# The last trio's small gate-up weights and its down weights loaded in halves of the contraction, in a mixture-of-experts block on one core

## The chip, the cores and the metric

The kernel runs on one core of a Trainium2 chip. The metric is the device time of one execution in microseconds (us), the median of several runs; a profiled execution gives the trace that is read below.

## What is computed

The block is one decoder layer on 256 tokens of width 1024: a mixer (a causal convolution and an attention, merged by gates), and behind it a mixture of experts. Only the experts matter here. Each of 256 tokens takes 8 of 64 experts, each expert is a gated product of inner width 256, and the weighted sum over the experts is added to the residual stream:

```
t = h.reshape(T, D)                       # T = 256 tokens, D = 1024
gu = jnp.einsum('cd,edf->cef', tc, w_experts_gate_up)      # 64 experts, (1024, 512) each
act = jax.nn.silu(gu[..., :EXPERT_DIM]) * gu[..., EXPERT_DIM:] * cc[..., None]
return jnp.einsum('cef,efd->cd', act, w_experts_down)      # 64 experts, (256, 1024) each
...
x = x + gate2 * moe_sublayer(h, ...)
```

An expert's gate-up weights are 2 MB in float32 and its down weights 1 MB, so the 64 experts are 192 MB of reads.

## The kernel before

The experts are sorted by how many tokens chose them, and worked off in two kinds of pass that take turns. A **big** pass is one expert with up to 128 tokens. A **trio** pass is three experts with few tokens at once: `MID` takes 64 columns of TensorE's array (as two windows of 32), and the two of `SMALL` take 32 columns each. One turn, a big pass and a trio pass, needs 12 MB of weights. The weights lie in four slots of one tensor, `raw` (slot 1 is `BIG`, 2 is `MID`, 0 and 3 are `SMALL`), each with a gate-up part (`w_gu`) and a down part (`w_dn`).

SyncE (SP) issues every load of expert weights on one queue. In `load_trio` it waits until the gate-up product of the trio before is done (`trio_gu`), issues the three gate-up loads (line 346), waits until that trio's down product is done (`trio_dn`), and issues the three down loads (line 350). `load_big` does the same for the big pass. Every load is one transfer of a whole matrix, in which each of the 128 partitions reads one run of memory: 16 KB for gate-up (8 rows of the contraction, `KD` = 8), 8 KB for down (2 rows, `KF` = 2). Each load adds 16 to a semaphore of its slot, `gu_in` or `dn_in`.

TensorE (PE) goes through a trio pass in `trio`: it waits for the tokens' activations (`hT_ready`), for the pass before (`st_ready`) and for all three gate-up loads, and multiplies over the 8 rows of the contraction for the four windows of columns (line 1729; each product is in float32 and shows as two MATMULs in the trace). `between` then scatters the result of the pass before into the accumulators (line 1638, eight products), turns the activations over (lines 1669 and 1677), and the down product follows (line 1739) into two banks of PSUM, `psY[0]` and `psY[1]`, one for each half `n` of the 1024 output columns. When half `n` is done, ScalarE (ACT) scales it into `y2` (line 740) and VectorE (DVE) writes its low part (line 1204). The next pass scatters both.

Behind the last trio pass comes the end of the kernel: for each half `n` PE scatters it (line 1638, four products, two for each half of the tokens), DVE multiplies by `gate2` (line 1254), GpSimd (POOL, line 524) and DVE (line 1258) add the residual stream, and SP writes the output (line 427).

Of the kernel before, what the change touches and what calls it, by code (L numbers as in the profile page):

```python
# [5 lines left out]
def hybrid_conformer_fox_moe_block(  # L6
# [18 lines left out]
    PART = 128  # L25
    SEQ, D = x.shape[1], x.shape[2]
    TH = SEQ // PART
    KD = D // PART
# [4 lines left out]
    KF = F // PART  # L33
# [7 lines left out]
    W = 512  # L41
# [17 lines left out]
    with ctx:  # L59
# [3 lines left out]
        def sem(name):  # L63
            return ctx.enter_context(nc.semaphore(name))
# [30 lines left out]
        aT = sb("aT", [PART, KF, PART])  # L95
# [85 lines left out]
        left, keycol, rank, size, start, leftr, ntc, c1, c2, m1, m2 = (work[:, 5120 + i:5121 + i] for i in range(11))  # L181
# [17 lines left out]
        psU, psY, psM = bank[0], bank[1:3], bank[3]  # L199
# [33 lines left out]
        def w_gu(b):  # L233
            return view(raw, b * SLOTW, GU, KD)

        def w_dn(b):
            return view(raw, b * SLOTW + GU, DN, KF)
# [5 lines left out]
        gu_in = [sem(f"gu_in{i}") for i in range(NW)]  # L243
        dn_in = [sem(f"dn_in{i}") for i in range(NW)]
# [37 lines left out]
        big_gu, trio_gu, big_dn, trio_dn, h2r_hi, h2r_lo = map(sem, (  # L282
            "big_gu", "trio_gu", "big_dn", "trio_dn", "h2r_hi", "h2r_lo"))
        hT_half = sem("hT_half")
        shd_in = sem("shd_in")
        extra_in = sem("extra_in")
        first_si, first_ps = sem("first_si"), sem("first_ps")
        hT_ready, silu_done, act_ready, t_done, aT_ready, si_ready, sit_done, st_ready = map(sem, (
            "hT_ready", "silu_done", "act_ready", "t_done", "aT_ready", "si_ready", "sit_done", "st_ready"))
# [4 lines left out]
        BIG, MID, SMALL = 1, 2, (0, 3)  # L294
        TRIO_COLS = [(MID, 0), (MID, 32), (SMALL[0], 64), (SMALL[1], 96)]
        TRIO_WINDOWS = [(MID, 0, 64), (SMALL[0], 64, 32), (SMALL[1], 96, 32)]

        def trio_rank(s, g, n_trio):
            return n_trio + 1 + g if s == MID else n_trio * 2 + 1 + 2 * g + SMALL.index(s)
# [10 lines left out]
        def expert_of(engine, j):  # L310
            return engine.value_load(tab[0:1, bass.ds(j + T_EXP, 1)], min_val=0, max_val=E - 1)
# [15 lines left out]
        def _(sp):  # L327
# [30 lines left out]
            e = expert_of(sp, 0)  # L358
# [3 lines left out]
            last = last_trio(sp)  # L362
            n_trio = last + 1
            es = [expert_of(sp, trio_rank(s, 0, n_trio)) for s in (MID,) + SMALL]
# [28 lines left out]
            def load_trio(g, between=None):  # L393
                es = [expert_of(sp, trio_rank(s, g, n_trio)) for s in (MID,) + SMALL]
                sp.wait_ge(trio_gu, g)
                for s, e in zip((MID,) + SMALL, es):
                    load_gu(s, e)
                if between is not None:
                    between()
                sp.wait_ge(trio_dn, g * 2)  # L400
                for s, e in zip((MID,) + SMALL, es):
                    load_dn(s, e)

            def load_shared():

                sp.wait_ge(gather_ps, KD * 4)
                sp.dma_start(shd_n0, shared_cols[:, :, 0:W]).then_inc(shd_in, 16)
                for k in range(KF):
                    sp.dma_start(shd_n1[k], shared_cols[:, k, W:2 * W]).then_inc(shd_in, 16)
# [10 lines left out]
            with sp.Fori(EXTRA, last) as g:  # L420
                load_trio(g)
                load_big(g + 1, g + 2, g + 2)
            load_trio(last)
            for n in range(2):
                for t in range(TH):
                    sp.wait_ge((fin_pool, fin_dve)[t], n + 1)
# [835 lines left out]
        def _(pe):  # L1262
            mm, tr = nc.tensor.matmul, nc.tensor.transpose
# [16 lines left out]
            n = TAPS + 3  # L1280
# [19 lines left out]
            for i in range(4):  # L1300
                for kk in range(2):
                    for t in range(TH):
                        if i == 0 and kk == 0:
                            pe.wait_ge(h1_ready, t + 1)
                        if i == 3 and kk == 0 and t == 0:
                            pe.wait_ge(rows_out, 1)
                        k = 2 * i + kk
                        ins = tr(bank[H1T_B[i]][:, kk * SEQ + t * PART:kk * SEQ + (t + 1) * PART],
                                 h1[:, t, k * PART:(k + 1) * PART], ident[:, :])
# [42 lines left out]
            for u, kind in enumerate(UNITS[:10]):  # L1352
                if u >= 4:

                    p = u - 4
# [5 lines left out]
                if kind == "v":  # L1361
                    for k in range(KD):
                        if u == 8 and k == KD // 2:
                            forget_and_stats()
                        ins = mm(bank[UNIT_B[u % 4]][:, :], h1T[:, k, (u % 2) * PART:(u % 2 + 1) * PART], w[:, k, :],  # L1365
                                 start=(k == 0), stop=(k == KD - 1))
# [3 lines left out]
                if u == 7:  # L1370
                    pe.wait_ge(wf_in, 16)
                    for k in range(KD):
                        q = 32 * (k % 4)
                        ins = mm(bank[5][q:q + 32, 0:SEQ], wf[:, k, :], h1T[:, k, :], start=(k < 4), stop=(k >= 4))
# [9 lines left out]
            for rnd in ((0, 3, 5, 6), (1, 2, 4, 7)):  # L1384
                for k in rnd:
                    g = slice(32 * (k % 4), 32 * (k % 4) + 32)
                    ins = mm(bank[UNIT_B[k // 2]][:, (k % 2) * SEQ:(k % 2 + 1) * SEQ], headrow[g, k, :], rs16[g, :],
                             start=True, stop=True)
# [62 lines left out]
            for p in range(HEADS // 2):  # L1451
# [10 lines left out]
                else:  # L1462
                    pe.wait_ge(conv_step, TAPS * KC)
                    pe.wait_ge(unit_out_act, 15)
                    for i in range(2):
                        for kk in range(2):
                            ins = mm(bank[MEAN_B[i]][:, kk * SEQ:(kk + 1) * SEQ], blk[:, :], cacc[:, 2 * i + kk, :], start=True, stop=True)
# [16 lines left out]
            for k in range(KC):  # L1484
                ins = mm(bank[0][32 * k:32 * k + 32, 0:SEQ], headsum[:, k, :], sqb[:, k, :], start=True, stop=True)
# [5 lines left out]
            for k in (0, 2, 1, 3):  # L1491
                g = slice(32 * k, 32 * k + 32)
                ins = mm(bank[1 + k // 2][:, (k % 2) * SEQ:(k % 2 + 1) * SEQ], headrow[g, k, :], rs16[g, :], start=True, stop=True)
# [14 lines left out]
            for t in range(TH):  # L1508
                for n in range(2):
# [4 lines left out]
                    for k in range(KD):  # L1514
                        ins = mm(bank[2 * t + n][:, :], gates[:, k, t * PART:(t + 1) * PART], w[:, k, :],  # L1515
                                 start=(k == 0), stop=(k == KD - 1))
# [48 lines left out]
            for t in range(TH):  # L1565
                ins = mm(bank[0][:, 128:128 + E], ones[:, :], sel[:, t, :], start=(t == 0), stop=(t == TH - 1))
            ins.then_inc(cnt_done, 1)
            pe.wait_ge(z_ready, 2)
            for t in range(TH):
                for s in range(t):  # L1570
                    mm(bank[3][:, 256 + t * E:256 + (t + 1) * E], ones[:, :], sel[:, s, :], start=(s == 0), stop=False)
                ins = mm(bank[3][:, 256 + t * E:256 + (t + 1) * E], before[:, :], sel[:, t, :], start=(t == 0), stop=True)
# [10 lines left out]
            for t in range(TH):  # L1583
                ins = tr(bank[3][:, t * PART:(t + 1) * PART], place[:, t, :], ident[:, :])
# [3 lines left out]
            for b, ks in ((acc[0], range(0, 4)), (psU, range(4, KD))):  # L1588
                for kk, k in enumerate(ks):
                    for t in range(TH):  # L1590
                        ins = mm(b[:, kk * PART:(kk + 1) * PART], h2[:, t, k * PART:(k + 1) * PART], SI[:, t, :],
                                 start=(t == 0), stop=(t == TH - 1))
# [124 lines left out]
                        ins = mm(psY[n][:, :], aT[:, k, :], wd[:, k, n * W:(n + 1) * W], start=(k == 0), stop=(k == KF - 1))  # L1717
                    ins.then_inc(big_dn, 1)

            def trio(i, g, early=False, shared=None):  # L1720
                if early:
                    chosen(i)
                pe.wait_ge(hT_ready, i + 1)
                pe.wait_ge(st_ready, i)
                for s in (MID,) + SMALL:
                    pe.wait_ge(gu_in[s], g * 16 + 16)
                for k in range(KD):
                    for s, c in TRIO_COLS:
                        ins = mm(psU[c:c + 32, :], hT[:, k, c:c + 32], w_gu(s)[:, k, :], start=(k == 0), stop=(k == KD - 1))  # L1729
                ins.then_inc(trio_gu, 1)  # L1730
                between(i, early, False, shared)
                for s in (MID,) + SMALL:
                    pe.wait_ge(dn_in[s], g * 16 + 16)
                for n in range(2):
                    if early:
                        emptied(i, n)
                    for k in range(KF):
                        for s, c in TRIO_COLS:
                            ins = mm(psY[n][c:c + 32, :], aT[:, k, c:c + 32], w_dn(s)[:, k, n * W:(n + 1) * W],  # L1739
                                     start=(k == 0), stop=(k == KF - 1))  # L1740
                    ins.then_inc(trio_dn, 1)
# [10 lines left out]
                big(g * 2 + 1, g + 1, g)  # L1752
                trio(g * 2 + 2, g)
            big(last * 2 + 1, n_trio, last)
            trio(last * 2 + 2, last)
            pe.wait_ge(st_ready, last * 2 + 2 + 1)
            for n in range(2):
                pe.wait_ge(y_lo, last * 4 + 4 + n + 1)
# [24 lines left out]
```

## Time and profile before

| what | value |
|---|---|
| median of 3 runs | 691.74 us (690.96 to 691.78) |
| the profiled execution's own time | 692.04 us |
| its span in the trace | 690.1 us |
| granted clock of TensorE, mean | 0.99 of full |
| PE busy | 652.3 us, 95% of the span |
| read from memory | 224.31 MB, 327 GB/s over the span |

The profile gives times from the start of the span. The profiled execution took 1.94 us more than its span and 0.30 us more than the median. PE busy says that TensorE has work nearly all the time, but the share is an average over stages: whether a stage waits for weights is seen only in that stage's rows.

### The profile page before, as it was taken

Reading aid. Unit: us, or ns where it says so; the run is one execution under the profiler, and the core shown is the slowest. Engines: PE = TensorE matmul, PEld = TensorE weight load, DVE = VectorE, ACT = ScalarE, POOL = GpSimd, SP = SyncE. Lnnn points to the kernel's source line nnn. Section 1 sums busy time; section 2 is a strip of 40 time slices with the busy share of each in tenths; the row PEclk is TensorE's granted clock in tenths of the full one; section 3 lists DMA queues with packets and bytes.
Section 4 is the critical chain, followed back from the end, with each engine's and each line's share of the span. In section 5 each row is a group of like instructions: output and inputs, shape, how many; then the busy total and the mean of one; then the engine's idle time right before and its main releaser. Section 6 shows DMA issues by size and latency. Waiting matters only on the chain.

```text
span 690.1 us, 9903 instructions
## 1 busy us (share of the span) xinstructions
PE 652.3 (95%) x3395; PEld 373.3 (54%) x3395; DVE 305.1 (44%) x696; ACT 170.8 (25%) x311; POOL 32.7 (5%) x67
## 2 busy tenths in 40 slices
PE   2899999999999999999999999999999998998996
PEld 0568864888877469545444445544444433433342
DVE  1358965998448666643324223232112232232224
ACT  2011124211240132122332223332212322232221
POOL 7001010000000101000000000000000000000001
PEclk9999999999999999999999999999999999999998
DMA  8998979133333302999999999999969999999991
GB/s 312 408 409 303 404 285 364 41 119 121 138 136 123 122 3 103 429 426 433 427 425 434 428 430 423 426 431 407 435 265 376 424 432 429 431 425 432 431 426 76
DMA packets 43453, 225.88 MB, mean 327 GB/s; under 512 B 3536, under 2 KB 3568, under 8 KB 29718
## 3 DMA queue, kind: packets, MB, share of 16 engines
q1 hardware_dynamic: 41832, 224.43, 79.5%
q10 hardware_dynamic: 1582, 0.94, 0.5%
q8 instruction: 23, 0.38, 0.2%
q14 instruction: 16, 0.13, 0.0%
HBM read 224.31 MB, written 1.05 MB: 327 GB/s over the span
## 4 chain that ended last, share of the span: by engine, by line
PE 80%; DMA 13%; DVE 3%; issue 1%; ACT 1%; SPq 1%; ACTq 0%; POOL 0%; DVEq 0%; POOLq 0%
PE bank L1319 15%; PE bank L1729 14%; DMA raw<-n_w_experts_gate_up_dram 12%; PE bank L1709 10%; PE bank L1717 5%; PE bank L1638 5%; PE bank L1739 5%; PE bank L1615 5%; PE bank L1475 4%; PE bank L1515 4%; PE bank L1365 2%; PE bank L1538 2%; DMA work<-in_k_norm_g_dram 1%; PE bank L1604 1%; PE bank L1276 1%
## 5 line engine op out<-in xcount | busy, mean ns | idle before, releaser
L1319 PE MATMUL bank<-work,ring 128*128 128x256 f32 x512 | 117.3, 385 | 1.8 <-ACT work L563 1.8
L1319 PEld LDWEIGHTS bank<-work,ring 128*128 128x128 f32 x512 | 96.9, 192 | 19.6 <-issue 6.4
L1729 PE MATMUL bank<-raw,hT 128*32 128x512 f32 x832 | 95.1, 610 | 8.4 <-DMA raw<-n_w_experts_gate_up_dram 8.4
L1709 PE MATMUL bank<-raw,hT 128*128 128x512 f32 x208 | 92.5, 597 | 0.3 <-issue 0.3
L1193 DVE TENSOR_TENSOR sg<-sg,bank 128x256 f32<-128x256 f32 x27 | 11.4, 421 | 142.4 <-ACT sg L729 142.4
L1729 PEld LDWEIGHTS bank<-raw,hT 128*32 128x32 f32 x832 | 27.8, 112 | 73.7 <-issue 73.7
L1709 PEld LDWEIGHTS bank<-raw,hT 128*128 128x128 f32 x208 | 38.6, 190 | 52.7 <-issue 52.6
L1638 PE MATMUL bank<-y,ST 128*128 128x512 f32 x216 | 64.7, 422 | 0.5 <-DVE y L1204 0.5
L729 ACT ACTIVATE sg<-bank 128x256 f32<-128x256 f32 x27 | 17.2, 635 | 188.6 <-PE bank L1729 94.8
L1179 DVE TENSOR_SCALAR SI<-iota,place,wt 128x32 f32<-128x32 f32 (+2 forms) x106 | 28.6, 314 | 55.4 <-issue 55.4
L914 DVE SCALAR_TENSOR_TENSOR work<-work,convc 128x256 f32<-128x256 f32 x120 | 51.0, 495 | 0.1
L1717 PE MATMUL bank<-raw,aT 128*128 128x512 f32 x112 | 50.5, 593 | 0.3 <-ACT aT L734 0.3
L1204 DVE SCALAR_TENSOR_TENSOR y<-bank,wcol,y 128x512 fp32r<-128x512 f32 x54 | 39.3, 748 | 21.6 <-ACT y L740 21.5
L740 ACT ACTIVATE y<-bank,wcol 128x512 fp32r<-128x512 f32 x54 | 37.0, 685 | 43.1 <-PE bank L1739 30.4
L1739 PE MATMUL bank<-raw,aT 128*32 128x512 f32 x416 | 47.3, 595 | 0.0
L1638 PEld LDWEIGHTS bank<-y,ST 128*128 128x128 f32 x216 | 38.0, 189 | 17.0 <-issue 9.7
L827 DVE SCALAR_TENSOR_TENSOR ring<-ring,sc 128x512 f32<-128x512 f32 x56 | 43.0, 768 | 2.0
L1198 DVE TENSOR_SCALAR ST<-bank 128x256 fp32r<-128x256 f32 x27 | 11.4, 424 | 46.1 <-PE bank L1677 46.1
L1717 PEld LDWEIGHTS bank<-raw,aT 128*128 128x128 f32 x112 | 20.2, 190 | 20.6 <-issue 20.1
L1475 PE MATMUL bank<-work,ring 128*128 128x256 f32 x128 | 28.4, 381 | 0.6 <-DVE work L972 0.6
L1515 PE MATMUL bank<-ring,work 128*128 128x512 f32 x64 | 27.9, 594 | 0.6 <-DVE work L1023 0.6
L1475 PEld LDWEIGHTS bank<-work,ring 128*128 128x128 f32 x128 | 24.1, 190 | 4.7 <-issue 1.6
(309 smaller groups left out, 593.0 us busy)
## 6 DMA issues: line engine op xcount, KB each, us to landing
raw<-n_w_experts_gate_up_dram SPq DMA_DIRECT2D x52, 2048.0 KB, 16.1
raw<-in_w_experts_down_dram SPq DMA_DIRECT2D x53, 1024.0 KB, 16.5
ring<-in_w_ada_dram SPq DMA_DIRECT2D x12, 2048.0 KB, 15.0
ring<-in_w_in_dram SPq DMA_DIRECT2D x8, 2048.0 KB, 11.5
ring<-in_w_out_dram SPq DMA_DIRECT2D x2, 2048.0 KB, 7.8
ring<-in_w_in_dram SPq DMA_DIRECT2D x2, 1024.0 KB, 17.8
ring<-in_w_attn_out_dram SPq DMA_DIRECT2D x1, 2048.0 KB, 9.0
ring<-in_w_conv_out_dram SPq DMA_DIRECT2D x1, 2048.0 KB, 7.5
```

The source lines that it names most:

```text
L740: a.activation(y2[:, 0, n * W:(n + 1) * W], psY[n][:, :], ACT.Copy, scale=wcol[:, 0:1]).then_inc(y_hi, 1)
L827: ins = v.scalar_tensor_tensor(adac[:, j % 2, :], w[:, k, :], sc[:, k:k + 1], adac[:, j % 2, :], ALU.mult, ALU.add)
L914: v.scalar_tensor_tensor(cacc[:, k, :], upad[:, k, bass.ds(j, SEQ)], convc[:, k, bass.ds(j, 1)], cacc[:, k, :], ALU.mult, ALU.add).then_in ...
L1204: v.scalar_tensor_tensor(y2[:, 1, n * W:(n + 1) * W], psY[n][:, :], wcol[:, 0:1], y2[:, 0, n * W:(n + 1) * W].bitcast(fp32), ALU.mult, ALU ...
L1319: ins = mm(b[:, at:at + SEQ], w[:, k, m * PART:(m + 1) * PART], h1T[:, k, :], start=(k == 0), stop=(k == KD - 1))
L1475: ins = mm(bank[3 + i][:, kk * SEQ:(kk + 1) * SEQ], w[:, k, m * PART:(m + 1) * PART], src[:, k, :], start=(k == 0), stop=(k == KC - 1))
L1515: ins = mm(bank[2 * t + n][:, :], gates[:, k, t * PART:(t + 1) * PART], w[:, k, :], start=(k == 0), stop=(k == KD - 1))
L1638: ins = mm(acc[2 * t + n][:, :], ST[:, t * PART:(t + 1) * PART], y2[:, s, n * W:(n + 1) * W], start=(start and s == 0), stop=(stop and s = ...
L1709: ins = mm(psU[:, :], hT[:, k, :], wg[:, k, :], start=(k == 0), stop=(k == KD - 1))
L1717: ins = mm(psY[n][:, :], aT[:, k, :], wd[:, k, n * W:(n + 1) * W], start=(k == 0), stop=(k == KF - 1))
L1729: ins = mm(psU[c:c + 32, :], hT[:, k, c:c + 32], w_gu(s)[:, k, :], start=(k == 0), stop=(k == KD - 1))
L1739: ins = mm(psY[n][c:c + 32, :], aT[:, k, c:c + 32], w_dn(s)[:, k, n * W:(n + 1) * W], start=(k == 0), stop=(k == KF - 1))
```

## The change

For the last trio alone the loads are cut. `MID`'s gate-up still comes whole. The gate-up of the two `SMALL` experts comes as four transfers: the first four rows of the contraction for both, then the other four for both, and these second halves report to a new semaphore, `tail_gu`. All three down loads come as two transfers each: row 0 of the contraction for the three experts, then row 1 (`tail_dn`). TensorE waits for the second halves only where it comes to them. For that the down product of this trio runs its loops in another order, contraction outside and output half inside.

```
+            def load_last_trio():
+
+                es = [expert_of(sp, trio_rank(s, last, n_trio)) for s in (MID,) + SMALL]
+                sp.wait_ge(trio_gu, last)
+                load_gu(MID, es[0])
+                for half in range(2):
+                    ks = slice(half * (KD // 2), (half + 1) * (KD // 2))
+                    for s, e in zip(SMALL, es[1:]):
+                        sp.dma_start(w_gu(s)[:, ks, :], w_experts_gate_up[0, bass.ds(e, 1), :, :].rearrange(
+                            "o (p k) n -> p (o k) n", p=PART)[:, ks, :]).then_inc(tail_gu if half else gu_in[s], 16)
+                sp.wait_ge(trio_dn, last * 2)
+                for k in range(KF):
+                    for s, e in zip((MID,) + SMALL, es):
+                        sp.dma_start(w_dn(s)[:, k, :], w_experts_down[0, bass.ds(e, 1), :, :].rearrange(
+                            "o (p k) n -> p (o k) n", p=PART)[:, k, :]).then_inc(tail_dn if k else dn_in[s], 16)
...
-            load_trio(last)
+            load_last_trio()
...
-            def trio(i, g, early=False, shared=None):
+            def trio(i, g, early=False, shared=None, final=False):
...
                 for k in range(KD):
+                    if final and k == KD // 2:
+                        pe.wait_ge(tail_gu, 32)
                     for s, c in TRIO_COLS:
...
+                if final:
+                    for k in range(KF):
+                        if k == 1:
+                            pe.wait_ge(tail_dn, 48)
+                        for n in range(2):
+                            for s, c in TRIO_COLS:
+                                ins = mm(psY[n][c:c + 32, :], aT[:, k, c:c + 32], w_dn(s)[:, k, n * W:(n + 1) * W],
+                                         start=(k == 0), stop=(k == KF - 1))
+                            if k == 1:
+                                ins.then_inc(trio_dn, 1)
+                    return
...
-            trio(last * 2 + 2, last)
+            trio(last * 2 + 2, last, final=True)
```

What SP issues for the last trio, in order (`raw` is the weight tensor, an ISA row works out the expert's address, the last figures are partitions x elements). Before:

```order
L346 ISA [waits trio_gu]
L346 DMA raw<-in_w_experts_gate_up_dram 128x4096
L346 ISA
L346 DMA raw<-in_w_experts_gate_up_dram 128x4096
L346 ISA
L346 DMA raw<-in_w_experts_gate_up_dram 128x4096
L350 ISA [waits trio_dn]
L350 DMA raw<-in_w_experts_down_dram 128x2048
```

With the change, to the first of the six down transfers:

```order
L346 ISA [waits trio_gu]
L346 DMA raw<-in_w_experts_gate_up_dram 128x4096
L412 ISA
L412 DMA raw<-in_w_experts_gate_up_dram 128x2048
L412 ISA
L412 DMA raw<-in_w_experts_gate_up_dram 128x2048
L412 ISA
L412 DMA raw<-in_w_experts_gate_up_dram 128x2048
L412 ISA
L412 DMA raw<-in_w_experts_gate_up_dram 128x2048
L417 ISA [waits trio_dn]
L417 DMA raw<-in_w_experts_down_dram 128x1024
```

Two transfers of 2 MB have become four of 1 MB, and each transfer of down weights has half its elements; the waits ahead of both groups are the same.

What PE does in the last trio pass, before (bank0 is `psU`, bank1 and bank2 are `psY`; between the two pieces lie the scatter and the turning, which don't change):

```order
L1729 MATMUL bank0<-raw,hT 32x512 [waits gu_in0,gu_in2,gu_in3,st_ready,hT_ready]
L1729 MATMUL bank0<-raw,hT 32x512 x31
...
L1739 MATMUL bank1<-raw,aT 32x512 [waits dn_in0,dn_in3,dn_in2,aT_ready]
L1739 MATMUL bank1<-raw,aT 32x512 x7
L1739 MATMUL bank2<-raw,aT 32x512 x8
```

With the change:

```order
L1747 MATMUL bank0<-raw,hT 32x512 [waits gu_in0,gu_in2,gu_in3,st_ready,hT_ready]
L1747 MATMUL bank0<-raw,hT 32x512 x15
L1747 MATMUL bank0<-raw,hT 32x512 [waits tail_gu]
L1747 MATMUL bank0<-raw,hT 32x512 x15
...
L1758 MATMUL bank1<-raw,aT 32x512 [waits dn_in0,dn_in3,dn_in2,aT_ready]
L1758 MATMUL bank1<-raw,aT 32x512 x3
L1758 MATMUL bank2<-raw,aT 32x512 x4
L1758 MATMUL bank1<-raw,aT 32x512 [waits tail_dn]
L1758 MATMUL bank1<-raw,aT 32x512 x3
L1758 MATMUL bank2<-raw,aT 32x512 x4
```

The number of products is the same. A wait has moved into the middle of each product, and bank1, the first output half, now gets its last product after 12 of 16 and not after 8 of 16.

## Rows read from the trace of the kernel before

**Rows 1.** The page's busy time by engine, and GB/s read in 40 slices.

```profile
PE 652.3 (95%) x3395; PEld 373.3 (54%) x3395; DVE 305.1 (44%) x696; ACT 170.8 (25%) x311; POOL 32.7 (5%) x67
GB/s 312 408 409 303 404 285 364 41 119 121 138 136 123 122 3 103 429 426 433 427 425 434 428 430 423 426 431 407 435 265 376 424 432 429 431 425 432 431 426 76
```

**Rows 2.** Chain that ended last, from 559 us: start, us, what.

```profile
559.63 20.26 DMA raw<-n_w_experts_gate_up_dram
...
638.53 8.60 PE bank L1729 x64
...
648.33 19.39 DMA raw<-n_w_experts_gate_up_dram
```

**Rows 3.** Timeline around the last trio's start: start, us, engine, line, tiles, count [idle before].

```profile
663.22 0.41 DVE L1199 TENSOR_REDUCE wcol<-bank 128x1 f32<-128x256 f32 x1
664.22 0.42 ACT L709 ACTIVATE hT<-work 128x256 f32 x1 [0.30 <-issue]
662.67 3.60 PE L1717 MATMUL bank<-raw,aT 128*128 128x512 f32 x8
667.86 7.08 PE L1729 MATMUL bank<-raw,hT 128*32 128x512 f32 x64 [1.58 <-DMA raw<-n_w_experts_gate_up_dram]
```

**Rows 4.** Timeline of the same place in an earlier turn, without a wait.

```profile
548.65 2.74 PE L1717 MATMUL bank<-raw,aT 128*128 128x512 f32 x6
551.31 7.07 PE L1729 MATMUL bank<-raw,hT 128*32 128x512 f32 x64
558.32 1.43 PE L1638 MATMUL bank<-y,ST 128*128 128x512 f32 x5
```

**Rows 5.** SP's issues for the last trio (merged), and their times from issue to landing.

```profile
647.29 1.37 SPq L346 DMA_DIRECT2D raw<-n_w_experts_gate_up_dram  x3
DMA to landing us min/median/max: 10.6/15.0/19.4
653.42 1.36 SPq L350 DMA_DIRECT2D raw<-in_w_experts_down_dram  x3
DMA to landing us min/median/max: 16.7/18.6/20.8
```

**Rows 6.** An early stretch: us, busy time of PE, PEld, DVE, ACT, POOL; clock, DMA share, GB/s.

```profile
30.00:40.00 10.00, 10.00 (x55) 6.84 (x57) 1.02 (x3) 0.00 (x0) 0.00 (x0) 0.83 1.05 407
```

**Rows 7.** DMA issues on the page: KB each, median us to landing.

```profile
out_dram<-xs SPq DMA_DIRECT2D x4, 256.0 KB, 2.0
```

**Rows 8.** Timeline of the tail, from the last down product on.

```profile
677.41 3.64 PE L1739 MATMUL bank<-raw,aT 128*32 128x512 f32 x32
679.40 0.69 ACT L740 ACTIVATE y<-bank,wcol 128x512 fp32r<-128x512 f32 x1 [2.42 <-PE bank L1739]
680.13 0.75 DVE L1204 SCALAR_TENSOR_TENSOR y<-bank,wcol,y 128x512 fp32r<-128x512 f32 x1 [1.85 <-ACT y L740]
680.98 0.50 PE L1638 MATMUL bank<-y,ST 128*128 128x512 f32 x1
681.32 0.86 PE L1638 MATMUL bank<-y,ST 128*128 128x512 f32 x3
681.12 0.69 ACT L740 ACTIVATE y<-bank,wcol 128x512 fp32r<-128x512 f32 x1 [1.03 <-PE bank L1739]
681.85 0.75 DVE L1204 SCALAR_TENSOR_TENSOR y<-bank,wcol,y 128x512 fp32r<-128x512 f32 x1 [0.97 <-ACT y L740]
682.51 1.28 DVE L1254 TENSOR_TENSOR iota<-bank,gate 128x512 f32<-128x512 f32 x2
686.33 1.26 DVE L1258 TENSOR_TENSOR xs<-xs,iota 128x512 f32<-128x512 f32 x1
```

**Rows 9.** The wait one turn earlier, its stretch, and the last trio's stretch.

```profile
638.53 1.93 PE L1729 MATMUL bank<-raw,hT 128*32 128x512 f32 x8 [3.04 <-DMA raw<-n_w_experts_gate_up_dram]
638.00:640.00 2.00, 1.47 (x8) 0.46 (x12) 1.34 (x3) 0.00 (x0) 0.00 (x0) 0.54 1.00 422
668.00:670.00 2.00, 2.00 (x21) 0.64 (x18) 1.30 (x4) 0.00 (x0) 0.00 (x0) 1.00 1.02 430
```

More of the change, by code:

```diff
@@ L285, in hybrid_conformer_fox_moe_block @@
         shd_in = sem("shd_in")
-        extra_in = sem("extra_in")
+        extra_in, tail_gu, tail_dn = map(sem, ("extra_in", "tail_gu", "tail_dn"))
         first_si, first_ps = sem("first_si"), sem("first_ps")
```

## The prediction

> **What bounds the kernel now.** I read four views, from wide to narrow. The page's busy times [rows 1] say that PE works 95% of the span, but the slices of memory traffic beside them say that from slice 17 to slice 39 the reads run at 423 to 435 GB/s in all but three slices: in the second half of the kernel the weights come as fast as they ever come. So either can be the bound there, and only the chain of waits tells which. It does [rows 2]: up to 559 us it is PE's work, and from then on it goes through loads of gate-up weights, four times, once a turn. The last of the four is the third load of the last trio, issued at 648.33, on which PE waits until 667.86.
>
> The timeline of that place [rows 3] gives the size of the wait. PE's product before it (line 1717) ends at 662.67 + 3.60 = 666.27, and the profile counts 1.58 us of idle ahead of the first gate-up product. The other two things that product waits for are long there: the activations since 664.22 + 0.42 = 664.64 and the state of the pass before since 663.22 + 0.41 = 663.63. So the weights alone end last. A turn without a wait [rows 4] shows what the place costs otherwise: line 1717 ends at 548.65 + 2.74 = 551.39 by the model and the gate-up product begins at 551.31, 0.08 us earlier. Without the wait PE would begin at about 666.20, which is 667.86 - 666.20 = 1.66 us sooner.
>
> **What the loads deliver, and when.** The issue times and landings [rows 5] show a queue that is served in order. The three gate-up loads are issued 0.52 us apart from 647.29 (1.37 us for three, the last at 648.33), and take 10.6, 15.0 and 19.4 us: they land at 657.9, 662.8 and 667.7, one 2 MB matrix each 4.9 us. So 1 MB takes 2.45 us. With the change `MID` lands at 657.9 as before, the two first halves at about 660.3 and 662.8, the two second halves at about 665.3 and 667.7. PE can take up the first halves when it is free at 666.20, which is 3.4 us after they landed. It comes to the second ones after half of the product. The whole takes 558.32 - 551.31 = 7.01 us [rows 4], so half is 3.5 us and the second halves are wanted at 669.7, 2.0 us after they landed. The wait is then gone, and the wait in the middle of the product costs nothing.
>
> **The down weights.** Whole, they land at 670.1, 672.5 and 675.3 (issued at 653.42 to 654.46, plus 16.7, 18.6 and 20.8) [rows 5], and the down product begins at 677.41 [rows 8]. It is on nobody's path now. If PE is 1.66 us earlier it begins at 675.75, so whole loads would still be there, but by 0.5 us only. In halves, the first three land about half of the way from 667.7 to 675.3, at 671.5, and the last at 675.3, and that is wanted at 675.75 + 1.8 = 677.55 (half of the 3.64 us of the product). The margin becomes 2.2 us. By itself this part buys nothing; it secures the other.
>
> **What the change adds.** (a) Five more transfers for SP to issue, at 0.52 us each, 2.6 us in all. They hide behind the backlog of the queue: the last gate-up half would be issued at 647.29 + 4 x 0.52 = 649.4, and the first gate-up load does not begin to move before 657.9 - 4.9 = 653.0. The last down half would be issued at about 656.0 and does not move before 667.7. The only thing behind them on SP is the output, ten microseconds after the last landing. Without the backlog the price would be up to 2.6 us. (b) Shorter runs of memory. Of halved rows the trace has no transfer, so I bound the cost: nothing at the low end, and at the high end the rate of an early stretch, 407 GB/s [rows 6], in which the input projections are read in runs of 2 KB, four times shorter than the gate-up halves. Against the 430 or so of the late slices [rows 1] that is 5 to 6%. The halved loads are 7 MB, 17.4 us, so at most 1.0 us, of which 0.6 us falls on the gate-up halves. Both are smaller than the margins of 2.0 and 2.2 us, so I take nothing on the path. (c) A cost per transfer, if the queue paid one between two of them: three 1 MB loads land within 675.3 - 667.7 = 7.6 us, or 2.53 us each, where half of a 2 MB load is 2.45. A fixed cost F with F + t = 2.53 and F + 2t = 4.9 is 0.16 us. Two more ahead of the last gate-up half make 0.3 us, five make 0.8: inside the margins again.
>
> The Trainium skill, DMA: Bandwidth & Descriptors, section Anatomy of one DMA, speaks against this change: it puts a fixed cost of about 2.0 us on each DMA, besides its bytes, measured on GpSimd's path, and its section Bandwidth advises 1 MiB or more for each. By that rule paid in full for each of the five added transfers, the last halves would come 10 us later and the kernel would end up slower; by the landings above, which come back to back, the trace does not agree for loads that wait in a queue.
>
> (d) The new order of the down product delays its first output half. Before, `psY[0]` is done after 16 of the 32 records of the product, now after 24. ACT picks up the two halves at 679.40 and 681.12 [rows 8], 1.72 us for 16 records, so 8 records are 0.86 us. Is that on the path? Told in the times of before: ACT would start on the first half at 680.26, DVE 0.73 us later (as 680.13 follows 679.40) at 680.99, done at 681.74, still ahead of the second half at 681.85. PE's scatter would start 0.85 us after DVE (as 680.98 follows 680.13), at 681.84, and its second product, which finishes the first half of the tokens, ends 0.73 us later (the second record starts at 681.32 and a record of this kind takes about 0.39): 682.57. DVE's multiplication (line 1254) stands at 682.51 now, straight behind the second half's line 1204, and from there to 686.33 DVE works without a break, so its start sets the end. It would start at about 682.62, 0.11 us later. That is what I take. The bounds are 0 (if the scatter is just in time) and 0.86 (if all of the delay got through).
>
> The sum: -1.66 + 0.11 = -1.55 us on the profiled execution, 692.04 to 690.49. That execution is 0.30 us above the median of the runs, so the median goes from 691.74 to about **690.2 us**. A change of 0.2%, 1.38 us, is about what a measurement of this kernel can tell from none, and the three runs before lie 0.8 us apart. So a success of the full size is only just visible.
>
> **The rivals.** *The reorder eats more:* the whole 0.86 us of (d) comes through, and the gain is 0.8 us: 690.9. Against it stand the steps above, in which DVE is still busy with the second half until 682.5. *The change does not do what it says:* the halves are moved side by side, not one after the other, so that the first ones too land near 667.7, and PE starts where it did: 691.74 + 0.11 = 691.9. The regular spacing of the landings [rows 5] speaks against it. *Slower:* each transfer pays a fixed cost in the queue. The nearest row is the output's: 256 KB take 2.0 us to land [rows 7], of which bytes are 0.6 us at 430 GB/s, so F = 1.4 us. Five more make the last down half land at 675.3 + 7.0 = 682.3, 4.75 us after it is wanted: -1.55 + 4.75 = +3.2, 694.9 us. It makes the kernel slower by over 0.2% from 680.5 on (677.55 + 1.55 + 1.38), or F = 1.04 us. The landings give 0.16. *More gained:* one turn earlier the wait was 3.04 us, and PE came out of it at a granted clock of 0.54 of full, near the lower of its two levels, 1.2 and not 2.4 GHz; that product took 8.60 and not 7.0 us, 1.6 us more. Ahead of the last trio it waited 1.58 us and kept the full clock [rows 2, 9]. In an execution where the last wait is longer the change saves more, the lost clock too. At half a microsecond more of wait the time is 689.7, and with a lost clock nearer 688. The three runs lie too close together for the latter to be common.
>
> **How the numbers follow.** The full gain as summed 0.74; the reorder eats more 0.09; no earlier landing 0.06; slower 0.04; more gained 0.07. The first spreads by the bounds of (d) from below and by the runs' own 0.8 us: 689.5 to 690.9. The range of 689.4 to 691.2 takes in the second rival and most of the last, and leaves out the third and the fourth, 0.10, and the edges. For the signs: the full gain clears 1.38 us by 0.17 only, so I give two thirds of it to faster, 0.50, and 0.24 to no visible change. With the last rival faster has 0.57, within 0.2% 0.39, slower 0.04.
>
> **What would show it.** In the changed kernel's timeline the last trio's first gate-up product should start within 0.1 us of line 1717's end, without an idle put down to a load, and its 64 records should run through in about 7.0 us with no wait at `tail_gu`. The first `SMALL` halves should land 2.4 us apart, near 660.3 and 662.8, and the last down half before the second part of the down product. From the down product's start to ACT's first row should be 2.85 us and not 1.99, to the second 3.71 as before, and DVE's line 1254 should follow 0.1 us later than it did. If instead an idle of over 1 us stands at the second gate-up half or the second down half, the transfers were slowed by being cut; if PE still starts at 667.8, the halves did not come in order.

## The result, and the profile after

The median went from 691.70 us (5 runs, 690.40 to 691.78) to 688.56 us (5 runs, 687.51 to 689.92): a ratio of 0.9964, with a 95% interval of 0.9947 to 0.9981. That is 3.1 us, twice the 1.55 that was summed, and the time lies below the predicted range. The sign was right and the size was not.

The profiled execution of the changed kernel is its slowest run, 689.92 us, with a span of 688.1. Against the one of before (692.04 and 690.1) it gained 2.1 us, so even the two traces that lie side by side don't hold all of the gain. The timeline of the place [rows 3], after the change (the big pass's down product is now line 1733, the trio's gate-up product 1747, the scatter 1654):

```profile
638.31 8.40 PE L1747 MATMUL bank<-raw,hT 128*32 128x512 f32 x64 [3.03 <-DMA raw<-n_w_experts_gate_up_dram]
...
662.27 3.60 PE L1733 MATMUL bank<-raw,aT 128*128 128x512 f32 x8
...
665.80 7.07 PE L1747 MATMUL bank<-raw,hT 128*32 128x512 f32 x64
...
672.80 1.43 PE L1654 MATMUL bank<-y,ST 128*128 128x512 f32 x5
```

The last gate-up product has no idle ahead of it. It begins 0.07 us before line 1733 ends by the model (665.87), and its 64 records run through in 7.00 us, without a stop at the second halves. It starts 2.06 us sooner than before: 1.66 of them as worked out, 0.22 because the trio one turn earlier began that much sooner (638.31 after 638.53 [rows 9]), and 0.18 because line 1733's product began 23.96 and not 24.14 us after that (that trio's gate-up product took 8.40 and not 8.60 us [rows 2]). The last two, 0.4 us, are no work of the change.

What SP issued, and the landings (the whole load, the gate-up halves at line 412, the down halves at line 417) [rows 5]:

```profile
646.92 0.33 SPq L346 DMA_DIRECT2D raw<-n_w_experts_gate_up_dram  x1
DMA to landing us min/median/max: 10.8/10.8/10.8
647.43 1.88 SPq L412 DMA_DIRECT2D raw<-n_w_experts_gate_up_dram  x4
DMA to landing us min/median/max: 12.7/15.6/18.6
653.04 5.10 SPq L417 DMA_DIRECT2D raw<-in_w_experts_down_dram  x6
DMA to landing us min/median/max: 15.9/17.5/19.1
```

`MID` lands at 657.7, the first half at 647.43 + 12.7 = 660.1 and the last, issued at 649.0, at 667.6. The prediction had 657.9, 660.3 and 667.7. The last down half is issued at 656.0 and lands at 675.1 (predicted 675.3). Counted from the start of the trio one turn earlier, which a landing released too, the last gate-up half lands 29.3 us later (the last whole load of before 29.2) and the last down half 36.8 (36.7). So the five added transfers cost less than 0.1 us each where they queue. The Trainium skill (DMA: Bandwidth & Descriptors, Anatomy of one DMA) states a fixed cost of about 2.0 us for each DMA, for GpSimd's path. The trace does not agree with such a price for each transfer in this queue of SP's, where the landings follow one another.

The tail [rows 8]:

```profile
675.37 3.64 PE L1758 MATMUL bank<-raw,aT 128*32 128x512 f32 x32
678.22 0.69 ACT L756 ACTIVATE y<-bank,wcol 128x512 fp32r<-128x512 f32 x1 [3.28 <-PE bank L1758]
678.94 1.61 DVE L1220 SCALAR_TENSOR_TENSOR y<-bank,wcol,y 128x512 fp32r<-128x512 f32 x2 [2.71 <-ACT y L756]
680.51 1.29 DVE L1270 TENSOR_TENSOR iota<-bank,gate 128x512 f32<-128x512 f32 x2
684.34 1.26 DVE L1274 TENSOR_TENSOR xs<-xs,iota 128x512 f32<-128x512 f32 x1
```

ACT's first copy comes 2.85 us after the down product begins (before 1.99, predicted 2.85), and DVE's multiplication 5.14 us after it (before 5.10, predicted 5.21). From the start of the product to the end of the last addition are 10.23 us and before 10.18: the new order costs 0.05 us.

### The profile page after: what moved, and what is told of

It reads as the page before. It is cut to its first block, busy times and chain, and to the rows that moved or that the text cites. A ratio compares the mean times of both kernels' runs of the same rounds, so it can differ in the third digit from the quotient of the medians.

```text
span 688.1 us, 9918 instructions
## 1 busy us (share of the span) xinstructions
PE 651.5 (95%) x3395; PEld 372.3 (54%) x3395; DVE 305.0 (44%) x696; ACT 170.8 (25%) x311; POOL 32.7 (5%) x67
## 4 chain that ended last, share of the span: by engine, by line
PE 83%; DMA 10%; DVE 3%; issue 1%; ACT 1%; ACTq 0%; SPq 0%; POOL 0%; POOLq 0%; DVEq 0%
PE bank L1335 15%; PE bank L1747 14%; PE bank L1725 11%; DMA raw<-n_w_experts_gate_up_dram 9%; PE bank L1654 6%; PE bank L1733 6%; PE bank L1768 5%; PE bank L1631 5%; PE bank L1491 4%; PE bank L1531 4%; PE bank L1381 2%; PE bank L1554 2%; DMA work<-in_k_norm_g_dram 1%; PE bank L1620 1%; PE bank L1292 1%
## 5 line engine op out<-in xcount | busy, mean ns | idle before, releaser
L1768 PE MATMUL bank<-raw,aT 128*32 128x512 f32 x384 | 43.7, 595 | 0.0
```

## The experiments

For the rest I compare a **section** of each trace: from the start of the gate-up product of the trio without a wait (551.31 in [rows 4]) to the end of the span. What happens ahead of it is the same work in both kernels. It is 690.1 - 551.31 = 138.8 us before and, from 551.07, 688.1 - 551.07 = 137.0 after. The expectations counted it from the end of the product ahead, about 0.07 us later. Where products are added, it begins with the first of them. The ratios are against runs of the kernel before that were taken beside each set.

### First set: the kernel again, half of it, and products in the waits

The theory, A: before the change the last landing fixed the start of the last trio, so whether the trio one turn earlier ran at full clock (7.0 us) or lost it (8.4 to 8.8 us) was hidden; now it reaches the end. Its first rival, B: the sum is all, and the rest is the chance of five runs.

`after_again` is the changed kernel once more.

> The changed kernel once more, unchanged, beside new runs of the kernel before. Theory A (the clock one turn earlier): before, the last load's landing set the start of the last trio, so it did not matter whether the trio one turn earlier ran at full or half clock (7.0 or up to 8.6 us); with the change PE starts the last trio when PE is ready, so that difference reaches the end. Then the runs spread over about 1.7 us or more, between 688 and 690 us, against about 1 us for the kernel before, and the median gain is 2 to 3.7 us, more than the 1.55 summed. Theory B (the summed gain is all, and the 3.1 us were the chance of a few runs): the median gain comes back to 1.5 to 2.1 us. Theory C (the cut loads move faster, or something in the whole stream got faster): the loads' landings in the trace come sooner than 4.9 us for 2 MB.

Median 687.97 us (8 runs, 685.93 to 690.70) against 691.85 (31 runs, 688.79 to 695.46): 0.9951, 0.9927 to 0.9975. So the large gain is not the chance of the first runs. The trace has its landings 2.5 us apart for each MB as before, which speaks against C (the loads themselves move faster), and a section of 137.5 us: nearly the gain that was summed, and no more. The kernel before spreads over 6.7 us, far more than the 1 us that I expected.

`gu_only` loads only the gate-up in halves:

```
-                for k in range(KF):
-                    for s, e in zip((MID,) + SMALL, es):
-                        sp.dma_start(w_dn(s)[:, k, :], ...).then_inc(tail_dn if k else dn_in[s], 16)
+                for s, e in zip((MID,) + SMALL, es):
+                    load_dn(s, e)
```

with the old loop in the down product.

> The gate-up half of the change alone: the SMALL gate-up loads in halves, the down loads whole and the down product in its old order. The prediction's sum: 1.66 us gained, nothing lost, and the whole down loads just in time (landing at 675.3, wanted at 675.4 to 675.75), so about the same time as the changed kernel's slow runs. Theory A adds: where PE is early (full clock one turn earlier) the whole down loads are late by up to 1.6 us, so the best runs are cut off at about 2.2 us of gain, and the median lies 0.5 to 1.5 us above that of the changed kernel. If the median is the same as the changed kernel's, the down halves buy nothing in any execution.

Median 690.29 us (12 runs), 0.9966, 0.9945 to 0.9987; 2.3 us above `after_again` on the same chip, where 0.5 to 1.5 was expected; the intervals overlap. Its trace shows what the down halves are for. Here the trio one turn earlier kept its clock:

```profile
636.49 7.07 PE L1745 MATMUL bank<-raw,hT 128*32 128x512 f32 x64 [1.33 <-DMA raw<-n_w_experts_gate_up_dram]
...
662.65 7.33 PE L1745 MATMUL bank<-raw,hT 128*32 128x512 f32 x64
...
673.56 3.64 PE L1755 MATMUL bank<-raw,aT 128*32 128x512 f32 x32 [1.01 <-DMA raw<-in_w_experts_down_dram]
```

PE comes to the last trio sooner, and then waits 1.01 us for whole down loads. The section is 137.2 us. Its last stretch, from the start of the last addition to the end, takes 4.1 us in `gu_only` and in `gu_hot` below, and 3.7 to 3.8 in all other traces; why was not tried.

`after_warm` and `before_warm` put products without use into the waits of the loop's trios, to keep PE from standing still:

```
                 pe.wait_ge(st_ready, i)
+                for _ in range(warm):
+                    mm(psM[:, :], ident[:, :], hT[:, 0:4, :].rearrange("p k n -> p (k n)"), start=True, stop=True)
                 for s in (MID,) + SMALL:
                     pe.wait_ge(gu_in[s], g * 16 + 16)
...
-                trio(g * 2 + 2, g)
+                trio(g * 2 + 2, g, warm=4)
```

> The changed kernel with four products added to each trio of the loop, ahead of its wait for weights, whose results (in the bank of the turned activations, rewritten later) nobody reads: 1.7 us of work in a wait of 1.3 to 3 us, so that PE does not stand still long enough to lose its clock. Theory A: no granted clock of half in the last three trios, PE reaches the last trio about 1.7 us sooner than in the first profile of the changed kernel (at about 664.2 and not 665.8), its runs lie close together near 687.5 to 688.3 us, 1.5 us or more below the changed kernel's slower runs. Theory B: the same time as the changed kernel, since more products can only cost.

> The same four products per trio in the kernel before. Theory A: the clock stays up there too, and still nothing is gained, since PE only waits longer for the last load: 691.0 to 692.0 us, PE's last gate-up product still begins at 667.7 to 667.9 after a wait that has grown from 1.6 to about 3 us (or a clock lost there, then up to 1.7 us slower). Rival: if the lost clock one turn earlier was on the path of the kernel before as well, it gains 1 us or more.

Both medians rose, 692.36 (1.0015, 0.9997 to 1.0033) and 692.96 us (1.0019, 1.0001 to 1.0037), with sections of 140.9 and 140.8 us. The dose was wrong: four products take 3.4 us and not 1.7, and the gate-up product follows them without a wait (`after_warm`):

```profile
640.19 3.60 PE L1742 MATMUL bank<-hT,ident 128*128 128x512 f32 x8
643.72 7.07 PE L1749 MATMUL bank<-raw,hT 128*32 128x512 f32 x64
```

PE had become the bound of every turn. They do not decide between A and B, but no load is waited for at the last trio of `before_warm` (667.45 us), so the change has no wait to take away there, and the sections are the same within 0.1 us. They also give PE's own turn: the product begins at 554.87 and 643.72 in its first and fourth turn, 29.62 us each, or 26.2 without the 3.43.

### Second set: three products, and the other half

> The kernel before with three added products (2.57 us by the first of these runs, 0.86 us each) ahead of the weights' wait of every trio in the loop and of the last trio, so that PE never stands still for over a microsecond there; a turn of PE is then 26.2 + 2.6 = 28.8 us, less than the 29.3 us that its loads take. Theory A: the last trio still begins at the landing of its last load, at full clock in every execution. From the gate-up product of the trio without a wait to the last trio's is 116.5 us, as in the first profile of the kernel before. If the kernel before loses the clock at the last trio in a part of its executions (each time 1.7 us), this one's median lies 0.5 to 1 us below it; if it never does, the two are the same. Rival: the loop itself becomes slower by the added work (0.5 us or more).

> The changed kernel with the same three products in the trios of the loop, none in the last. PE then reaches the last trio 26.2 us after the one before began, at 664.7 on the scale of the first profile of before (667.86 there), after the first halves have landed (662.8). Theory A: no wait at the last trio, 3.2 us sooner than whole loads allow, 0.1 us given back in the tail: about 3 us below the hot kernel before. Theory B (the gain is the 1.55 us summed whatever the clock did one turn earlier): about 1.5 us below it.

> The gate-up half of the change alone, with the same three products. PE wants the down weights 9.55 us after 664.7, at 674.25, and whole they land at 675.3: a wait of 1 us, less the 0.1 us that the old order of the down product saves. Theory A: about 2 us below the hot kernel before and 0.9 us above the hot changed kernel, with a wait of about 1 us ahead of the last down product in the trace. If the down halves buy nothing, it equals the hot changed kernel.

Medians 692.48 (1.0012, 0.9995 to 1.0030), 688.52 (0.9964, 0.9948 to 0.9980) and 689.08 us (0.9969, 0.9950 to 0.9989); sections 139.9, 137.4 and 138.0. Three were still too many: no turn had a wait left, and the last trio of `before_hot` has 2.6 us of them on its path, which is just the 2.5 us between it and `after_hot`. As a test of A against B the three are inconclusive. `gu_hot` again waits for its down loads at the end, 0.24 us and not the 1 us expected, and its section is 0.6 us longer than that of `after_hot`: 0.3 up to the down product, the rest in that last stretch.

`dn_only` is the other half: gate-up loads whole, the down loads and the down product as in the change.

> The down half of the change alone: gate-up loads whole, down loads in halves, the down product in the new order. Every theory: no gain, since the down loads were not waited for; the tail's 0.1 us more. Within 0.5 us of the kernel before. In the trace the last trio's first gate-up product waits for a load, and between the start of the last down product and ScalarE's first copy of it are 2.85 us where it was 1.99, DVE's multiplication 0.1 us later. If it gains over 1 us, the gain of the change does not come from the gate-up halves.

Median 691.82 us, 0.9991 (0.9970 to 1.0012), section 139.2 us:

```profile
638.98 8.42 PE L1741 MATMUL bank<-raw,hT 128*32 128x512 f32 x64 [3.02 <-DMA raw<-n_w_experts_gate_up_dram]
668.30 7.07 PE L1741 MATMUL bank<-raw,hT 128*32 128x512 f32 x64 [1.72 <-DMA raw<-n_w_experts_gate_up_dram]
...
677.85 3.64 PE L1752 MATMUL bank<-raw,aT 128*32 128x512 f32 x32
680.70 0.69 ACT L752 ACTIVATE y<-bank,wcol 128x512 fp32r<-128x512 f32 x1 [3.27 <-PE bank L1752]
683.01 1.29 DVE L1266 TENSOR_TENSOR iota<-bank,gate 128x512 f32<-128x512 f32 x2
```

The wait for the gate-up is back and nothing is gained; DVE starts 5.16 us after the product, 0.06 later than before. The gain belongs to the gate-up halves; the down halves add to it only where the clock was kept one turn earlier and PE comes sooner (`gu_only`). `dn_only` is also a second trace in which the clock is lost one turn before the last trio, as in the first trace of before, and its section is 0.4 us longer: two executions with the same losses differ by that much.

### Third set: two products, and the kernel before again

> The kernel before with two added products (1.72 us) ahead of the weights' wait in the trios of the loop, none in the last trio. PE's turn is then 26.2 + 1.7 = 27.9 us, under the 29.3 us of its loads, so the loop stays bound by the loads, the waits there shrink to about 1.3 us and keep the clock. The last trio's wait grows to about 3 us, as long as those after which the clock was seen at half. Theory A, with its second half (before the change, one of two neighbouring trios loses the clock, in part of the executions the last): the last gate-up product takes 8.4 to 8.8 us and not 7.0, and the median lies 1 us or more above the kernel before with products in the last trio too. Rival: the last landing sets the end alone; both the same.

> The same with two products in the last trio as well, so that its wait too is about 1.3 us and no clock is lost: the kernel before with its clock kept. Theory A: from the end of the product ahead of the trio without a wait to the end of the span 138.7 us, as in the first profile of before, in every execution; its median lies below the kernel before by 0.5 us or more if that loses the clock at its last trio in a good part of the executions, and equals it if it hardly ever does.

> The changed kernel with the two products in the trios of the loop. Its last trio begins when PE is ready, 26.2 us after the one before began, about 3.1 us sooner than the last landing allows, its second halves and the down halves just in time. Theory A: 3 us below the kernel before with its clock kept, 4.5 us below the one that loses it at the last trio. Theory B (1.55 us whatever the clock did): 1.5 us below both.

> The kernel before once more, for another profile: its runs have spread from 688.8 to 695.5 us. Theory A: in this one either the trio one turn before the last loses the clock (8.4 to 8.8 us for its gate-up product) and the last keeps it after a wait of 1.6 us, as in the first profile, or the other way about, with a wait of about 3 us and 8.4 to 8.8 us at the last; the section from the trio without a wait to the end is 138.7 us in the one case and about 140.3 in the other. What is left of the spread lies ahead of that section.

Now the loop stayed bound by its loads. The last two gate-up products of `before_w2` and of `before_w2l`, and the last of `after_w2` (in two halves):

```profile
637.79 7.07 PE L1731 MATMUL bank<-raw,hT 128*32 128x512 f32 x64 [1.31 <-DMA raw<-n_w_experts_gate_up_dram]
...
667.04 8.77 PE L1731 MATMUL bank<-raw,hT 128*32 128x512 f32 x64 [3.01 <-DMA raw<-n_w_experts_gate_up_dram]
```

```profile
638.48 7.07 PE L1731 MATMUL bank<-raw,hT 128*32 128x512 f32 x64 [1.32 <-DMA raw<-n_w_experts_gate_up_dram]
...
667.83 7.08 PE L1731 MATMUL bank<-raw,hT 128*32 128x512 f32 x64 [1.40 <-DMA raw<-n_w_experts_gate_up_dram]
```

```profile
635.08 7.07 PE L1749 MATMUL bank<-raw,hT 128*32 128x512 f32 x64 [1.31 <-DMA raw<-n_w_experts_gate_up_dram]
...
661.25 3.64 PE L1749 MATMUL bank<-raw,hT 128*32 128x512 f32 x32
665.05 3.64 PE L1749 MATMUL bank<-raw,hT 128*32 128x512 f32 x32 [0.16 <-DMA raw<-n_w_experts_gate_up_dram]
```

Each did what A says: sections of 140.5 us where the clock is lost after a wait of 3.01 us at the last trio, 138.8 where it is not, and 135.9 with the change and the clock kept, 2.9 us below. B's 1.5 is out in these traces, of which there is one of each kernel. In the medians, 692.13 (1.0000, 0.9980 to 1.0020), 691.78 (0.9992, 0.9973 to 1.0012) and 686.43 us (0.9925, 0.9900 to 0.9950), the first two can't be told apart, and my 1 us between them was a miss: the runs of each spread over 5 to 6 us. The median of `after_w2` (6 runs) lies 5.3 us below that of `before_w2l`, more than the 2.9 of the sections; the rest is not explained.

`before_look` (692.00 us, 0.9999, 0.9977 to 1.0021) is the same kernel as before, and its trace is not:

```profile
666.15 8.62 PE L1729 MATMUL bank<-raw,hT 128*32 128x512 f32 x64 [3.02 <-DMA raw<-n_w_experts_gate_up_dram]
666.00:668.00 2.00, 1.85 (x12) 0.63 (x16) 1.38 (x3) 0.00 (x0) 0.00 (x0) 0.50 1.01 426
```

Here the trio one turn earlier took 7.1 us at full clock, PE waited twice as long ahead of the last trio (3.02 us against 1.58 in [rows 3]) and came out of it at 0.50, the lower of the clock's two levels. The section is 140.4 us.

### Fourth set: which of the two patterns the changed kernel takes

Without added products the traces show two patterns, call them **early** (the clock is lost one turn before the last trio) and **late** (lost at the last, or, after the change, not lost there).

> The changed kernel unchanged, for its section from the end of the product ahead of the trio without a wait to the end of the span. Both profiles of it so far lost the clock one turn before the last trio (137.0 and 137.4 us); where it keeps the clock there, as in the kernel with added products, the section should be 135.6 to 136.0 us, at the floor that the last loads set. If a section without that loss still takes 137 us, the second pattern is worth nothing in the changed kernel itself.

> The same kernel and the same two values, 137.0 to 137.4 or 135.6 to 136.0 us, for the share of the two patterns. The median of its runs should stay 2.5 to 4 us below the kernel before.

> The kernel before once more: its section should be 138.7 us with the clock lost one turn before the last trio, or 140.3 with it lost at the last, as in the two profiles so far; a third value would mean that something else moves it.

Medians 688.99 (0.9966, 0.9953 to 0.9980) and 687.78 us (0.9954, 0.9932 to 0.9975) for the changed kernel, 690.62 (1.0003, 0.9987 to 1.0019) for the other; 690.90 for the runs of before beside them. `after_look` is early again, at 137.5 us. `after_look2` is late:

```profile
635.23 7.07 PE L1747 MATMUL bank<-raw,hT 128*32 128x512 f32 x64 [1.32 <-DMA raw<-n_w_experts_gate_up_dram]
661.39 3.64 PE L1747 MATMUL bank<-raw,hT 128*32 128x512 f32 x32
665.27 3.64 PE L1747 MATMUL bank<-raw,hT 128*32 128x512 f32 x32 [0.24 <-DMA raw<-n_w_experts_gate_up_dram]
671.41 3.64 PE L1758 MATMUL bank<-raw,aT 128*32 128x512 f32 x32
```

PE starts as soon as it is free, and now it is the second halves that it waits for, 0.24 us. The section is 135.9 us, at the floor that the loads set. `before_look2` is late, and its section 140.1:

```profile
664.88 8.47 PE L1729 MATMUL bank<-raw,hT 128*32 128x512 f32 x64 [3.02 <-DMA raw<-n_w_experts_gate_up_dram]
```

| section, us | before | after the change | gain |
|---|---|---|---|
| early | 138.8 | 137.0, 137.5, 137.5 | 1.3 to 1.8 |
| late | 140.4, 140.1 | 135.9 | 4.2 to 4.5 |

## Why the prediction was wrong

**The wait and the loads** came out as told: the chain's last load is gone from the path, the halves landed within 0.2 us of the times given, neither product of the last trio stopped at its second half in the early pattern, and the gain of this term in the early pattern is 1.35 to 1.85 us (the sections' gain and the tail's 0.05), around the 1.66 that was worked out. **The tail** cost 0.05 and not 0.11 us, between its bounds. **The down weights**: "by itself this part buys nothing" held (`dn_only`). The margin of 0.5 us for whole loads belongs to the early pattern, where no run has the gate-up halves with whole down loads; the last down half landed 0.3 us before the down product began (675.1 and 675.37). In the late pattern whole loads are too late: in `gu_only` the down product begins 124.2 us after the section's start, in `after_look2` 123.2.

**The step that failed is the sum** "on the profiled execution, 692.04 to 690.49", carried over to the median, and in it the term of 1.66 us for the wait. I took the trace of before for all; that it was of the early pattern, in which the sum nearly holds, was chance. In the late pattern the same term is about 4.3 us: a wait of 3.02 us (`before_look`, `before_look2`) and the 0.08 by which the product overlaps the one ahead of it [rows 4], less the 0.24 that PE waits for the second halves, and 1.4 to 1.55 us for the lost clock of the last gate-up product (8.47 and 8.62 us in place of 7.07), for which the sum had no term. The last rival, *more gained*, had this mechanism, a longer last wait that also loses the clock, and a time near 688; I gave it 0.07, because "the three runs lie too close together for the latter to be common". Three runs could not tell that: 31 later ones spread over 6.7 us, and two of the three traces of before are late.

What I had not seen is the other side: with the wait gone PE's own path sets the end in the early pattern. A clock kept one turn earlier bought nothing before (138.8 us in `before_w2l`, where it is kept, as in the early pattern, where it is lost); after the change it is worth another 1.1 to 1.6 us, down to the floor of the loads. The late pattern costs 1.3 to 1.6 us more than the early one before and 1.1 to 1.6 less after, and the gain there is 4.2 to 4.5 us, from one late trace after the change (`after_w2` has the same section). If both were equally common the mean would be (1.5 + 4.35) / 2 = 2.9 us; the medians of the four sets of runs of the changed kernel gave 3.1, 3.9, 1.9 and 3.1. Of the nine traces without added products (before, after, `gu_only` and `dn_only`, whose loops are the same) five are early and four late. How common each is in the runs without a trace is not known, so the agreement of the mean is no proof.

Left open is what decides the pattern. It is set at the first of the four waits and alternates from there: after a loss PE is late and the next wait is 1.3 to 1.7 us and keeps the clock, after a kept clock the next is about 3.0, and the clock was lost after each of the twelve of about 3.0 in the traces. But at the first, the clock was lost after waits of 2.47, 2.51, 2.55, 2.79 and 2.86 us, and kept after 2.29, 2.36, 2.52 and 2.69: the length alone does not decide.

The experiments point to a version that may be faster than both: the change with two products in each wait of the loop's trios (`after_w2`), which holds the late pattern's section without a lost clock, 686.43 us, 5.2 us below the kernel before. That it is faster than the plain change is not shown: the two were not run on the same chip, and their intervals overlap.

## What to carry to other kernels

A wait that ends at a fixed landing hides how PE got there. Taking it away exposes the path behind it, with all that varies in that path, so the gain has to be worked out for each of the patterns that the path can take, from more than one trace. Look at the waits ahead of the removed one: here it was short in the first trace (1.58 us) because the one a turn earlier had cost the clock, and long (3.02 us) in traces where that one had not. And a product of which only the first half is wanted at once could here be fed by halves at under 0.1 us for each added transfer, while the queue had a backlog.

## What the runs showed of the hardware

**The start of the kernel varies by 3 us, and it was shortest where the clock was full.** The section began at 548.0 to 548.4 us in the four traces whose granted clock was full from 20 to 40 us, and at 548.9 to 551.4 in the thirteen others. Among those the clock's mean does not order them: 548.9 to 551.4 at 0.91, 550.2 to 550.5 at 0.83. What the lower clock cost there was not tried. The stretch 20 to 40 us in `after_look2`, in the first profile of before and in `after_look`:

```profile
20.00:40.00 20.00, 17.77 (x126) 12.16 (x125) 4.60 (x13) 1.16 (x3) 0.00 (x0) 1.00 1.05 408
```

```profile
20.00:40.00 20.00, 17.77 (x103) 12.97 (x106) 3.52 (x10) 1.02 (x2) 0.00 (x0) 0.91 1.05 408
```

```profile
20.00:40.00 20.00, 17.77 (x110) 11.96 (x108) 3.19 (x9) 1.02 (x2) 0.00 (x0) 0.83 1.05 408
```

The 3.3 us are about half of the 6.7 us over which the runs of before spread, in code that the change does not touch.

**An issue that took 2.1 us.** SP issues most of the expert loads in 0.33 us each. The row of the down halves in the changed kernel:

```profile
L417 SPq DMA_DIRECT2D raw<-in_w_experts_down_dram x6: 332/333/2133, 653.0 to 656.0; - x6
```

The long one is the last, from 656.0 to about 658.1: the eleventh of the last trio's transfers, and it ended 0.4 us after the first of the eleven had landed (657.7). The eleventh was long in the other traces of the changed kernel too (1.35, 1.62 and 2.99 us), in `after_hot` (2.41) and in `after_w2` (2.89), and ended from 0.2 us ahead of that landing to 0.8 behind it. In `dn_only`, with nine transfers and not eleven, all six took 2.95 us together, without a long one. In `after_warm` the first of the eleven had landed (659.5) before the last was issued (660.1), and none took over 0.34 us. This fits a wait of SP for a place in the queue, but how many places there are was not tried. No load is issued behind it, so it cost nothing here.
